# A hybrid decoder step on one core: first convolution taps and weight rounding on ScalarE, two blocks from weights split in place, and the samples' attention reordered

## Chip, cores and metric

One core of one Trainium2 chip runs the whole kernel in one launch. The metric is device time in microseconds (us), the median of repeated runs.

## The reference

One layer of a decoder serves a prompt of 1024 tokens and 8 samples of one token each, with the same weights. What matters here is the part between the first norm and the branch products:

```python
h = rmsnorm(x, p['norm1_g']) * (1 + sc1) + sh1
(z, xs, bm, cm, dtr, q, k, v, qi, ki, wi, gs, ga) = jnp.split(
    h @ p['w_in'], split_points(IN_SPLITS), axis=-1)
xbc, new_conv = causal_conv(jnp.concatenate([xs, bm, cm], axis=-1), conv_state,
                            p['conv_w'], p['conv_b'])
xs, bm, cm = jnp.split(xbc, ...)
y_ssm, new_ssm = ssm_branch(z, xs, bm, cm, dtr, ssm_state, ...)
...
def causal_conv(xbc, conv_state, w, b):
    full = jnp.concatenate([conv_state.astype(xbc.dtype), xbc], axis=1)
    out = sum(full[:, i:i + L] * w[i] for i in range(SSM_CONV)) + b
    return jax.nn.silu(out), full[:, -(SSM_CONV - 1):]
```

So `z` (2048 columns, later through SiLU) and `x`, `B`, `C` (3072 columns) are matrix products of `h` (1032 rows) with `w_in`; `x`, `B`, `C` then go through a depthwise convolution of four taps and SiLU. The samples attend to at most 64 of 257 keys that an index score selects; their keys and values lie in pages of a cache, found through a page table. All is float32, and each large product is made of three passes: weights and activations are each split into a rounded part and a rest, and three of the four products are summed.

## The kernel before

The stages follow each other, each in a block of its own that all engines leave together: first norm, projections, selection with the branch gates, the prompt's attention, **the samples' attention** (`attend_samples`, L1235 on), **the stream** (`stream`, L1653 on), the scan, and the merge with the FFN. The change lies in the two in bold.

**Weights.** `weight_slabs` lists pieces of weights in the order in which they are used. A ring of three slots (`K.ring`, RING = 3) holds them; slab n lies in slot n % 3. A wide slab has 256 columns (1 MB); a narrow one has 128 columns (512 KB) and fills the left half of its slot. `rest_of` is a view of the same memory: for a narrow slab GpSimd writes the rounded weights into the right half and then the rest over the raw weights in the left half, so that it is split in place. Such a slot can't be loaded again before the products with it are done. A wide slab of the stream is split into two other buffers instead, `S.w_hi` and `S.w_lo`, of two slots each (`split_stream_slab`, L1640): GpSimd rounds it (a cast, L1644) and subtracts (L1646).

**The samples' attention.** TensorE's order is written by hand. Between its parts it makes six units of the first two blocks of z (`z_unit`, 24 products each, from two narrow slabs). The chain of the attention itself: pages of index keys are transposed, scored (L1403), VectorE finds the 64 best (L1585 to L1596), pages of keys are transposed (L1412), then come sums for the decays (L1417 to L1419), the transposes of the modulation rows (`modT`, L1424, which wait for the loads of `mod`), the products of queries and keys (L1430), the bias of the selection (L1433), the softmax on VectorE and ScalarE (L1605 to L1611), the gates of the two residuals (`gate`, L1369, which read `mod` too), the transposed probabilities (L1441), the values (L1453, L1455), the heads' transposes (L1462) and the spread of small head vectors (L1468). SyncE's queue issues in its own order: index pages, key pages, the five loads of `mod` (L1319, L1320), a store of prompt rows, value pages, the slabs, and at the end, after the last slab's load, the store of the samples' result `y_s` (L1336). The block ends when that store has landed.

**The stream.** 32 blocks of 128 columns (z and x in the order of `STREAM`), each in three units of 24 products (`unit`, L1840; 344 columns each), 96 units in all, into four PSUM banks. ScalarE empties the banks: `keep_z` (SiLU and a store) or `keep_x` (a copy into `pre`). A unit waits until the bank of the unit four before is empty. VectorE convolves each x block of 1024 tokens (`convolve`, L1974 on): a copy of the last columns (L1987), the first tap with the bias (L1988), three more taps (L1991). ScalarE then applies SiLU and issues the store (`silu`, L1904 to L1908), three units after the block's last. Six convolutions belong to each of four groups; between them VectorE has the samples' own convolution (`sample_conv`) and states (`sample_states`, two for each group), for which GpSimd first spreads and decays (`spread_bc`, L1805, and `decay_states`, L1813). GpSimd's order is fixed too: one slab's split per six units, with the spreads and decays between. The first wide slab is split by ScalarE (L1935) and VectorE (L2075) in two halves, and unit 0 waits for it; before unit 0 TensorE sums the decays of the heads (L1886).

## Time and profile before

The three runs before took 2698.28, 2703.94 and 2705.6 us, median 2703.94. The profiled execution took 2710.51 us, of which 2708.8 are the span from the first instruction to the last.

| What | Value |
|---|---|
| Profiled execution | 2710.51 us (span 2708.8) |
| TensorE busy | 2575.2 us, 95% |
| VectorE, GpSimd, ScalarE busy | 1595.8 (59%), 836.6 (31%), 690.8 us (26%) |
| Mean granted TensorE clock | 0.969 of full speed |
| Samples' attention | 793.5 to 880.6 us |
| Stream | 880.6 to 1301.5 us |

Times in the rows are us from the span's start. A row of a timeline says when the work began, how long it took, engine, line, operation, tile written and tiles read, and in brackets how long the engine stood idle before it and what ended that. A clock of 0.50 is the lower of TensorE's two levels.

### The profile page before, as it was taken

What the parts mean: (1) busy time and instruction counts of PE and PEld (TensorE: products, weight loads), DVE (VectorE), ACT (ScalarE), POOL (GpSimd) and SP (SyncE); (2) the same over time, 40 slices, a digit from 0 to 9 for tenths busy, and PEclk for the clock granted to TensorE, in tenths of its full rate; (3) what the DMA queues carried; (4) which work ended last, traced back from release to release, by engine and by line L of the source; (5) the groups of instructions that cost most, each with busy time, mean ns of one, the idle gap of its engine ahead of it and who ended that gap; (6) DMA issues with size and microseconds to landing.
All of it is one profiled execution on the core that took longest, in us unless ns stands there. A gap on an engine that the chain in (4) does not pass through costs nothing. (4 is left out here: it accounts for less than half of the span.)

```text
span 2708.8 us, 42259 instructions
## 1 busy us (share of the span) xinstructions
PE 2575.2 (95%) x17186; PEld 2332.5 (86%) x17186; DVE 1595.8 (59%) x2707; ACT 690.8 (26%) x1450; POOL 836.6 (31%) x450
## 2 busy tenths in 40 slices
PE   6999999999997989999799899999999999999997
PEld 5998799988885989899566699999989898989895
DVE  5765899975552876683699735555652425242525
ACT  4233211167751211211577410111200000000002
POOL 1221542300010535333365522222432222222223
PEclk8999999989997999999899899999999999999999
DMA  7234365452114643332566444222021202020201
GB/s 240 75 117 133 102 189 174 124 133 79 40 56 95 216 125 121 116 125 87 154 187 189 138 130 151 94 102 63 33 63 32 63 32 63 32 63 32 63 32 63
DMA packets 329672, 279.26 MB, mean 103 GB/s; under 512 B 21782, under 2 KB 302750, under 8 KB 329393
## 3 DMA queue, kind: packets, MB, share of 16 engines
q1 hardware_dynamic: 296646, 211.93, 26.6%
q10 hardware_dynamic: 25456, 56.00, 5.6%
q0 software_dynamic: 7376, 8.61, 1.1%
q8 instruction: 137, 2.24, 0.3%
q14 instruction: 57, 0.47, 0.1%
HBM read 202.12 MB, written 74.50 MB: 102 GB/s over the span
## 5 line engine op out<-in xcount | busy, mean ns | idle before, releaser
L2592 PE MATMUL ps<-h_lo,w_hi 128*128 128x344 f32 x1472 | 471.4, 320 | 2.0 <-POOL h_lo L2869 2.0
L2594 PE MATMUL ps<-h_hi,w_lo 128*128 128x344 f32 x1472 | 470.1, 319 | 0.0
L2593 PE MATMUL ps<-h_hi,w_hi 128*128 128x344 f32 x1472 | 470.0, 319 | 0.0
L2571 POOL CAST w_hi<-ring 128x2048 fp32r<-128x2048 f32 (+1 forms) x50 | 96.6, 1931 | 734.6 <-PE ps L2594 666.0
L2592 PEld LDWEIGHTS ps<-h_lo,w_hi 128*128 128x128 f32 x1472 | 277.2, 188 | 2.5 <-issue 2.2
L2594 PEld LDWEIGHTS ps<-h_hi,w_lo 128*128 128x128 f32 x1472 | 277.2, 188 | 0.0
L2593 PEld LDWEIGHTS ps<-h_hi,w_hi 128*128 128x128 f32 x1472 | 276.7, 188 | 0.3
L2592 PE MATMUL ps<-s_h_lo,s_w_hi 128*128 128x344 f32 x768 | 252.5, 329 | 17.0 <-ACT pre L1931 14.7
L3137 DVE TENSOR_TENSOR ps<-ps,f_silu 128x344 f32<-128x344 f32 x66 | 34.6, 524 | 377.4 <-ACT f_silu L2926 377.4
L2594 PE MATMUL ps<-s_h_hi,s_w_lo 128*128 128x344 f32 x768 | 247.6, 322 | 0.0
L2593 PE MATMUL ps<-s_h_hi,s_w_hi 128*128 128x344 f32 x768 | 247.5, 322 | 0.0
L2573 POOL TENSOR_TENSOR w_lo<-ring,w_hi 128x2048 fp32r<-128x2048 f32 (+1 forms) x50 | 234.0, 4680 | 4.0
L2926 ACT ACTIVATE f_silu<-ps 128x344 f32<-128x344 f32 x66 | 30.2, 458 | 680.0 <-PE ps L2594 680.0
L2592 PE MATMUL ps<-s_h_lo,ring_rests 128*128 128x344 f32 x528 | 172.4, 326 | 2.3 <-POOL ring_rests L759 2.2
L881 DVE TENSOR_SCALAR_CACHE_REDUCE reached<-score,threshold_bits 128x384 uint8<-128x384 f32 (+5 forms) x192 | 171.5, 943 | 2.2
L2594 PE MATMUL ps<-s_h_hi,ring_rests 128*128 128x344 f32 x528 | 170.0, 322 | 0.0
L2593 PE MATMUL ps<-s_h_hi,ring_rests 128*128 128x344 f32 x528 | 169.8, 322 | 0.0
L2592 PEld LDWEIGHTS ps<-s_h_lo,s_w_hi 128*128 128x128 f32 x768 | 146.5, 191 | 19.8 <-ACT pre L1931 15.0
L2592 PE MATMUL ps<-w_lo,hidden 128*128 128x512 f32 x352 | 141.3, 402 | 7.6 <-DVE o_gate L3167 7.6
L2593 PEld LDWEIGHTS ps<-s_h_hi,s_w_hi 128*128 128x128 f32 x768 | 146.4, 191 | 1.9 <-issue 1.9
L2594 PEld LDWEIGHTS ps<-s_h_hi,s_w_lo 128*128 128x128 f32 x768 | 146.2, 190 | 0.0
L2593 PE MATMUL ps<-w_hi,hidden 128*128 128x512 f32 x352 | 139.1, 395 | 0.0
(490 smaller groups left out, 5933.7 us busy)
## 6 DMA issues: line engine op xcount, KB each, us to landing
ring<-in_w_ffn_in SPq DMA_DIRECT2D x44, 512.0 KB, 5.1
ring<-in_w_in SPq DMA_DIRECT2D x20, 1024.0 KB, 5.4
ring<-in_w_ada SPq DMA_DIRECT2D x19, 1024.0 KB, 7.6
ring<-in_w_in SPq DMA_DIRECT2D x30, 512.0 KB, 8.2
s_post<-post ACTq DMA_DIRECT2D x24, 512.0 KB, 2.6
chunk_place<-s_post SPq DMA_DIRECT2D x32, 384.0 KB, 3.8
ring<-in_w_ffn_out SPq DMA_DIRECT2D x10, 1024.0 KB, 5.0
s_sig<-sig ACTq DMA_DIRECT2D x16, 516.0 KB, 6.7
```

The source lines that it names most:

```text
L881: a = v.tensor_scalar(reached[:, at:at + P * (i + 1)], score_of(i), thr_f[:, i:i + 1], None, ALU.is_ge, ALU.add, accum_out=count[:, i:i + 1])
L2571: self.nc.gpsimd.tensor_copy(hi, raw).then_inc(self.hi_done, 1)
L2573: self.nc.gpsimd.tensor_tensor(lo, raw, hi.bitcast(F32), ALU.subtract).then_inc(self.split, 1)
L2592: nc.tensor.matmul(out, ah, bl, start=(i == 0), stop=False)
L2593: nc.tensor.matmul(out, ah, bh, start=False, stop=False)
L2594: mm = nc.tensor.matmul(out, al, bh, start=False, stop=(i == len(terms) - 1))
L2926: nc.scalar.activation(silu[:, i % 2, :], ps[:, 2 * (i % 3), 0:CW], ACT.Silu).then_inc(silu_done, 1)
L3137: v.tensor_tensor(prod, prod, silu[:, i % 2, :], ALU.mult).then_inc(act_done, 1)
```

## The change

In the slabs' list, four blocks of z (not two) become narrow slabs, so that the stream's first two blocks come from slabs that are split in place: one by GpSimd in the prompt's attention (with the first two), one at the end of its work in the samples' attention. The stream's first wide slab is then the one that was second.

In the samples' attention, SyncE issues the loads of `mod` before the key pages from its queue; TensorE makes the `modT` transposes after the transposed probabilities instead of before the queries' products, and the two gates after the values; VectorE's steps on `modT` move along; and the store of `y_s` is issued before the last slab's load. The order of the z products between changes with it.

In the stream, TensorE begins with unit 0 and sums the decays after it; the split by ScalarE and VectorE is gone. ScalarE makes the first tap of each of the 24 convolutions (Identity with a scale and a bias per row) and rounds all 15 wide slabs; GpSimd only subtracts. VectorE makes the other three taps after it. ScalarE rounds slab j + 2 right behind the last bank of slab j, in its program order; it makes a block's first tap right behind the bank copy of its last unit and behind the SiLU of the block before.

```diff
-Z_EARLY = 2
+Z_EARLY, Z_NARROW = 2, 4
...
-    for i in range(Z_EARLY):
+    for i in range(Z_NARROW):
         add("early", (k8(0, P), cols(A["w_in"], C_Z + P * i, P)))
-    for part in STREAM:
+    for part in STREAM[1:]:
...
-            for j in range(Z_EARLY):
+            for j in range(RING):
                 n = K.span["early"][0] + j
                 pool.wait_ge(*ring_landed(K, n))
...
+            pool.wait_ge(pv_ps, 1)
+            n = zfirst + RING
+            pool.wait_ge(*ring_landed(K, n))
+            raw, lo = slab_of(K, n)[:, :, 0:P], rest_of(K, n)
+            nc.gpsimd.tensor_copy(lo[:, :, P:2 * P], raw).then_inc(z_rounded, 1)
+            pool.wait_ge(z_rounded, 1)
+            nc.gpsimd.tensor_tensor(lo[:, :, 0:P], raw, lo[:, :, P:2 * P].bitcast(F32), ALU.subtract)
...
             load_pages(sp, "cache_kidx", ipage, i_in, 5, 11)
+            for q in range(4):
+                sp.dma_start(mod[9 * q:9 * q + 9, :], A["s_mod"][32 * q:32 * q + 9, :]).then_inc(mod_in, 16)
+            sp.dma_start(mod[36:MR, :], A["b_ada"][0, 2 * D:6 * D].partition_broadcast(9)).then_inc(mod_in, 16)
             load_pages(sp, "cache_k", kpage, k2_in, 8, 16)
             for s in K.finished:
                 sp.sem_clear(s)
-            for q in range(4):
-                sp.dma_start(mod[9 * q:9 * q + 9, :], A["s_mod"][32 * q:32 * q + 9, :]).then_inc(mod_in, 16)
-            sp.dma_start(mod[36:MR, :], A["b_ada"][0, 2 * D:6 * D].partition_broadcast(9)).then_inc(mod_in, 16)
...
+            sp.wait_ge(y_done, 1)
+            sp.dma_start(A["s_att"].rearrange("k p n -> p k n")[:, :, SEQ:NT], T.y_s[:]).then_inc(y_out, 16)
             sp.wait_ge(z_sum, Z_EARLY * TC)
             load_z_slab(sp, 1)
-            sp.wait_ge(y_done, 1)
-            sp.dma_start(A["s_att"].rearrange("k p n -> p k n")[:, :, SEQ:NT], T.y_s[:]).then_inc(y_out, 16)
...
             z_unit(3, 4, KB)
-            gate(0)
-            pe.wait_ge(gate_done, 1)
-            gate(1)
-            pe.wait_ge(modT_step, 1)
             pe.wait_ge(diag_done, 1)
...
             mm(ps[0:DEC, 0, 256:256 + P], whoT[:], sdiag[:], start=True, stop=True).then_inc(pe_pT, 1)
-            pe.wait_ge(decays, 3)
-            z_unit(4, 0, 3)
+            pe.wait_ge(mod_in, 80)
+            pe.wait_ge(pick_done, 5)
+            for a, part in enumerate((1, 2)):
+                for k in range(KB):
+                    m = mm(ps[:, 4, (8 * a + k) * 9:(8 * a + k) * 9 + 9], mod[:, D * part + P * k:D * part + P * k + P], pick[:],
+                           start=True, stop=True)
+            m.then_inc(modT_ps, 1)
             pe.wait_ge(pT_done, 1)
...
             m.then_inc(pv_ps, 1)
-            z_unit(4, 3, 5)
+            gate(0)
+            pe.wait_ge(decays, 3)
+            z_unit(4, 0, 2)
             pe.wait_ge(pv_done, 1)
+            pe.wait_ge(modT_step, 1)
...
             m.then_inc(pe_out, 1)
+            pe.wait_ge(gate_done, 1)
+            gate(1)
+            z_unit(4, 2, KB)
             pe.wait_ge(sdec, 1)
...
             m.then_inc(spread_ps, 1)
-            z_unit(4, 5, KB)
             z_unit(5)
...
 def split_stream_slab(K, S, pool, j):
-    n = K.span["g0"][0] + j
-    pool.wait_ge(*ring_landed(K, n))
+    n = K.span["g0"][0] - 1 + j
     raw, hi, lo = K.ring[:, n % RING, :], S.w_hi[:, j % 2, :], S.w_lo[:, j % 2, :]
-    K.nc.gpsimd.tensor_copy(hi, raw).then_inc(K.sw_rounded, 1)
     pool.wait_ge(K.sw_rounded, j)
     K.nc.gpsimd.tensor_tensor(lo, raw, hi.bitcast(F32), ALU.subtract).then_inc(K.sw_split, 1)
...
-                if u % (2 * TC) == 0:
-                    for j in ([0, 1] if u == 0 else [u // (2 * TC) + 1]):
-                        if j + RING < NSLAB:
-                            sp.wait_ge(*((K.sw_split, j) if j else (w0_split, 2)))
-                            load_slab(first + j + RING)
+                if u == 0:
+                    sp.wait_ge(gemm, TC)
+                    load_slab(first + 2)
+                elif u == 2 * TC:
+                    sp.wait_ge(gemm, 2 * TC)
+                    load_slab(first + 3)
+                if u and u % (2 * TC) == 0 and u // (2 * TC) + RING < NSLAB:
+                    sp.wait_ge(K.sw_split, u // (2 * TC))
+                    load_slab(first + u // (2 * TC) + RING)
...
+                w_lo = w
+                if i < 2:
+                    wh = wl = rest_of(K, narrow + i)
+                    w, w_lo = slice(P, 2 * P), slice(0, P)
                 product(nc, ps[:, u % 4, 0:CW], [
-                    (wh[:, k, w], wl[:, k, w], h_hi[:, k, cols], h_lo[:, k, cols]) for k in range(KB)]).then_inc(gemm, 1)
+                    (wh[:, k, w], wl[:, k, w_lo], h_hi[:, k, cols], h_lo[:, k, cols]) for k in range(KB)]).then_inc(gemm, 1)
...
+            def first_tap(q):
+                b = feature(q // FBS, q % FBS)
+                if q < FBS:
+                    act.wait_ge(pre_in[q % NPRE], 16 * (q // NPRE + 1))
+                    if q == 0:
+                        act.wait_ge(conv_zeroed, 1)
+                else:
+                    act.wait_ge(pre_done, TC * (q - FBS) + TC)
+                if q >= NPOST:
+                    act.wait_ge(post_out[q % NPOST], 16 * (q // NPOST))
+                a.activation(post[:, q % NPOST, :], pre[:, q % NPRE, 0:SEQ], ACT.Identity, bias=K.vecs[:, 96 + b:97 + b],
+                             scale=K.vecs[:, b:b + 1]).then_inc(conv_first, 1)
+
+            def round_slab(j):
+                act.wait_ge(*ring_landed(K, first + j))
+                a.copy(S.w_hi[:, j % 2, :], K.ring[:, (first + j) % RING, :]).then_inc(K.sw_rounded, 1)
+
+            for q in range(NPOST):
+                first_tap(q)
+            round_slab(1)
+            first_silu = [2, 3, 4, 6, 7, 9]
             for u in range(NU + 7):
...
+                if u in (4, 5, 7):
+                    first_tap(NPOST + (4, 5, 7).index(u))
+                if u % (2 * TC) == 2 * TC - 1 and (u + 1) // (2 * TC) + 1 < NSLAB:
+                    round_slab((u + 1) // (2 * TC) + 1)
                 for (g, f), end in last_unit.items():
                     if u == end + 3:
                         silu(FBS * g + f)
+                    if u == end:
+                        first_tap(FBS * g + f)
...
-                link(v.tensor_scalar(to, src[:, 0:SEQ], K.vecs[:, b:b + 1], K.vecs[:, 96 + b:97 + b], ALU.mult, ALU.add),
-                     conv_step, nconv)
+                dve.wait_ge(conv_first, q + 1)
...
-            for i, half in enumerate((slice(0, SLAB // 2), slice(SLAB // 2, SLAB))):
-                dve.wait_ge(w0_rounded, i + 1)
-                v.tensor_tensor(S.w_lo[:, 0, half], K.ring[:, first % RING, half], S.w_hi[:, 0, half].bitcast(F32),
-                                ALU.subtract).then_inc(w0_split, 1)
+            convolve(0, 0)
             dve.wait_ge(acs_ps, 1)
...
-            for f in range(FBS):
+            for f in range(1, FBS):
                 convolve(0, f)
```

## Rows read from the trace of the kernel before

**Rows 1.** TensorE's waits, 790 to 1310: total us, times, longest.

```profile
PE ps L2592 <- ACT pre L1931: 14.7, 2, 9.0
...
PE ps L1886 <- PEq L1238: 8.5, 1, 8.5
...
PE ps L1424 <- DMA mod<-in_b_ada: 3.9, 1, 3.9
PE ps L2592 <- DVE s_w_lo L2075: 2.3, 1, 2.3
...
PE ps L1369 <- ACT mod L1514: 1.1, 1, 1.1
```

**Rows 2.** Timeline of TensorE, 780 to 900: start, us, work, idle before and releaser.

```profile
825.31 6.99 PE L1424 MATMUL ps<-mod_pick,mod 45*128 45x9 f32 x32 [3.94 <-DMA mod<-in_b_ada]
832.24 10.21 PE L1430 MATMUL ps<-skT,sqx 128*128 128x257 f32 x32
...
859.94 4.95 PE L1468 MATMUL ps<-spread,mod 32*128 32x17 f32 x32
...
871.87 0.31 PE L1351 MATMUL ps<-s_h_hi,ring_rests 128*128 128x344 f32 x1
880.67 3.59 PE L1886 MATMUL ps<-le,s_dta 128*32 128x128 f32 x16 [8.48 <-PEq L1238]
```

**Rows 3.** Waits of SyncE's own DMA queue, 870 to 1310: total us, times, longest.

```profile
SPq L1238 <- DMA s_att<-y_s: 6.9, 1, 6.9
```

**Rows 4.** Busy time per stretch: engines (instructions), clock share, DMA share, GB/s.

```profile
834.00:838.00 4.00, 4.00 (x11) 3.08 (x11) 0.00 (x0) 0.00 (x0) 0.00 (x0) 0.50 0.39 76
838.00:842.00 4.00, 4.00 (x19) 3.48 (x18) 0.00 (x0) 0.00 (x0) 0.00 (x0) 0.96 0.02 4
...
900.00:950.00 50.00, 50.00 (x317) 48.71 (x317) 38.18 (x36) 12.72 (x25) 26.01 (x13) 1.00 0.61 203
```

**Rows 5.** Timeline of SyncE's DMA issues, 780 to 930.

```profile
802.05 8.12 SPq L1294 DMA_DIRECT2D kv_page<-in_cache_k  x8
813.63 1.49 SPq L1319 DMA_DIRECT2D mod<-s_mod  x4
...
872.66 0.58 SPq L1336 DMA_DIRECT2D s_att<-y_s  x1
```

**Rows 6.** Timeline of VectorE, 780 to 905: the samples' softmax.

```profile
843.11 0.43 DVE L1605 COPY sprob<-ps 128x257 f32<-128x257 f32 x1 [9.96 <-PE ps L1433]
...
845.44 0.29 DVE L1611 TENSOR_SCALAR sdiag<-ident,sprob 128x128 f32<-128x128 f32 x1
```

**Rows 7.** Timeline of ScalarE, 872 to 1310.

```profile
872.77 0.35 ACTq L1484 DMA_DIRECT2D s_z<-v  x1
880.64 2.00 ACT L1935 CAST s_w_hi<-ring 128x1024 fp32r<-128x1024 f32 x2 [7.90 <-PEq L1238]
...
994.17 1.06 ACT L1906 ACTIVATE post<-post 128x1024 f32<-128x1024 f32 x1 [21.28 <-DVE post L1991]
...
1002.98 0.45 ACT L1931 COPY pre<-ps 128x344 f32<-128x344 f32 x1 [1.28 <-PE ps L2594]
```

**Rows 8.** Timeline of VectorE, 872 to 1310: the convolution.

```profile
888.92 0.80 DVE L1988 TENSOR_SCALAR post<-pre,vecs 128x1024 f32<-128x1024 f32 x1
889.75 3.92 DVE L1991 SCALAR_TENSOR_TENSOR post<-pre,vecs,post 128x1024 f32<-128x1024 f32 x3
...
986.06 8.08 DVE L1991 SCALAR_TENSOR_TENSOR post<-pre,vecs,post 128x1024 f32<-128x1024 f32 x3
```

**Rows 9.** Timeline of GpSimd, 872 to 1310.

```profile
897.65 5.46 POOL L1646 TENSOR_TENSOR s_w_lo<-ring,s_w_hi 128x2048 fp32r<-128x2048 f32 x1
...
967.04 6.06 POOL L1813 TENSOR_TENSOR stt<-stt,s_hx 128x512 f32<-128x512 f32 x4
983.55 1.92 POOL L1644 CAST s_w_hi<-ring 128x2048 fp32r<-128x2048 f32 x1 [10.45 <-PE ps L2594]
985.55 4.86 POOL L1646 TENSOR_TENSOR s_w_lo<-ring,s_w_hi 128x2048 fp32r<-128x2048 f32 x1
```

More of the change, by code:

```diff
@@ L1419, in _ @@
             mm(ps[:, 7, 0:NC], K.ones[:], dta, start=True, stop=True).then_inc(sums, 1)
-            pe.wait_ge(mod_in, 80)
-            pe.wait_ge(pick_done, 5)
-            for a, part in enumerate((1, 2)):
-                for k in range(KB):
-                    m = mm(ps[:, 4, (8 * a + k) * 9:(8 * a + k) * 9 + 9], mod[:, D * part + P * k:D * part + P * k + P], pick[:],
-                           start=True, stop=True)
-            m.then_inc(modT_ps, 1)
             pe.wait_ge(key_moved, DEC)
@@ L1614, in _ @@
             v.tensor_copy(spT[:].rearrange("p j h -> p (j h)"), ps[:, 0, 0:NPAGE * P]).then_inc(pT_done, 1)
+            dve.wait_ge(modT_ps, 1)
+            v.tensor_copy(K.modT[:, 2:4].rearrange("p a k s -> p (a k s)"), ps[:, 4, 0:144]).then_inc(modT_step, 1)
+            dve.wait_ge(modT_step, 1)
+            sc = K.modT[:, 3, :, :]
+            v.tensor_scalar(sc, sc, 1.0, None, ALU.add).then_inc(modT_step, 1)
+            dve.wait_ge(modT_step, 2)
+            v.tensor_tensor(sc, sc, K.vecs[:, 128:136].unsqueeze(2).to_broadcast([P, KB, 9]), ALU.mult)
             dve.wait_ge(pv_ps, 1)
@@ L1654, in stream @@
     nc, A, ps = K.nc, K.A, K.ps
-    first = K.span["g0"][0]
+    first = K.span["g0"][0] - 1
+    narrow = K.span["early"][0] + Z_EARLY
     PW = CONV - 1 + NT
@@ L1841, in unit @@
                 i, c = u // TC, u % TC
-                if u % (2 * TC) == 0:
-                    pe.wait_ge(*((K.sw_split, i // 2) if u else (w0_split, 2)))
+                if u and u % (2 * TC) == 0:
+                    pe.wait_ge(K.sw_split, i // 2)
                 if u >= 4:
@@ L1883, in sum_sample_squares @@
                 a.then_inc(yss_ps, 1)
-            for c in range(TT):
-                a = mm(ps[0:HEADS, 4 + c // 4, P * (c % 4):P * (c % 4) + P], S.dta[:, c, :], K.le[:], start=True, stop=True)
-            a.then_inc(acs_ps, 1)
             for u in range(NU + 6):
@@ L1890, in _ @@
                     unit(u)
+                if u == 0:
+                    for c in range(TT):
+                        a = mm(ps[0:HEADS, 4 + c // 4, P * (c % 4):P * (c % 4) + P], S.dta[:, c, :], K.le[:], start=True, stop=True)
+                    a.then_inc(acs_ps, 1)
                 for g in range(GROUPS):
@@ L1931, in keep_x @@
                 a.copy(pre[:, q % NPRE, CONV - 1 + CW * c:CONV - 1 + CW * c + CW], ps[:, u % 4, 0:CW]).then_inc(pre_done, 1)
-            act.wait_ge(*ring_landed(K, first))
-            for half in (slice(0, SLAB // 2), slice(SLAB // 2, SLAB)):
-                a.copy(S.w_hi[:, 0, half], K.ring[:, first % RING, half]).then_inc(w0_rounded, 1)
-            first_silu = [3, 4, 6, 8, 9, 11]
+            def first_tap(q):
[17 more added lines that the diff above has]
+            first_silu = [2, 3, 4, 6, 7, 9]
             for u in range(NU + 7):
```

22 lines of the change are left out of this document (5 added, 17 removed).

## The prediction

> **What bounds the kernel now.** The page's shares say only that TensorE is busy for 95% of the span. Where it stands still is asked of its waits over the two changed stages [rows 1]: behind ScalarE's bank copies 14.7 us (two waits, one of 9.0), at the first stage's end 8.5, behind the load of `mod` 3.9, behind the first slab's split 2.3, behind a gate's copy 1.1. Next, TensorE's own timeline places them [rows 2]: `modT` begins at 825.31 after 3.94 us idle, the last z product ends at 872.2, and the stream's first work starts at 880.67 after 8.48. SyncE's waits say what that end is: 6.9 us for the landing of `s_att<-y_s` [rows 3]. Last, short stretches show a cost that no wait shows: 11 of the queries' products in 4 us at clock 0.50 (the lower level) and 19 at 0.96 [rows 4].
>
> For the 9.0 us the releaser leads back: the bank copy stood in ScalarE behind a SiLU that waited 21.28 us for VectorE's convolution [rows 7]. In that convolution three taps took 8.08 us, where they take 3.92 elsewhere [rows 8]; GpSimd's cast (1.92) and subtraction (4.86) of a slab ran in just these microseconds [rows 9]. So VectorE is the late one, and GpSimd's slab work makes it later.
>
> **The samples' attention.** (a) `mod` is used later, when its loads are long in: 3.94 us go [rows 2].
>
> (b) Between the gates now stand z products and transposes, so the first gate's copy is covered: 1.1 go [rows 1].
>
> (c) Clock. At the full level the queries' products take 4/19 = 0.21 us each [rows 4], 32 of them 6.7; they took 10.21 [rows 2]: 3.5 lost today. The 32 `modT` products took 6.99, the 32 like ones of the spread 4.95 [rows 2]: 2.0 more if they run as those. The queries' products now directly follow dense work; `modT` follows a wait for the softmax. I take 3.5 and half of the 2.0, 4.5. Bounds: 0, and 7.6, if the 33 z products that today fill the 7.3 us after the spread ran at 50/317 = 0.158 each [rows 2, 4], 2.1 less, too.
>
> (d) New: the transposed probabilities wait for the softmax, 843.11 to 845.73, 2.6 us [rows 6]; half a z unit, 12 x 0.158 = 1.9, covers it: 0.7 lost.
>
> (e) New: the key pages are issued behind `mod`'s five loads, 1.49 us for four of them, so 1.8 later, and their own issue takes 8.12 [rows 5]. `mod` was used 11.7 us after its issue (813.63 to 825.31) [rows 2, 5]; if the pages wait for all of that, they come 10 late. Range 0 to 10; I take 1.0, near the shift of the issue, since some of it is covered by the index scores ahead, and since `mod` had the prompt's store, a 1 MB load and the value pages for company, which it now precedes. SyncE's later issues move by the same 1.8; the value pages have the softmax, the transposes and `modT` as cover, over 8 us.
>
> Sum of (a) to (e): 3.94 + 1.1 + 4.5 - 0.7 - 1.0 = 7.8, so the last z product ends at about 864.
>
> (f) The end. Of the 8.48 us there remains what hangs on the last z unit: its SiLU and the issue of the store, done at 873.12 [rows 7], 0.9 after that product, and some 0.5 for all engines to leave. The `y_s` store is now issued with six eighths of a z unit, the spread and a whole unit still to come: 18 x 0.158 + 4.95 + 3.8 = 11.6 us [rows 2, 4], against the 7.5 that it needs today, behind the load (872.66 to the end) [rows 2, 5]; the second gate's store goes ahead of it, which eats some of this. So 7.1 go. The 1 MB load that was ahead of it is late next: the stream's first wide slab lands some microseconds into the stream. The two narrow slabs that GpSimd splits in addition lie beside the prompt's attention and beside the gates: nothing, and up to 2 if VectorE's head copies wait for it.
>
> Samples' attention: 14.9. Bounds: 14.9 - 9 - 4.5 = 1.4, and 14.9 + 3.1 + 1 = 19.
>
> **The stream.** (g) Its start. Today come 3.59 us of decay sums at half pace, then the wait of 2.3 [rows 1, 2], then units of 24 products, 24 x 0.158 = 3.79 each [rows 4]. Now unit 0 begins at once and the sums follow it. The wait goes in any case: 2.3. If TensorE comes with its full clock, because it stood for 1.4 us and not 8.48, the sums take 1.8 less and unit 0 loses nothing to the clock (the unit after the 9.0 lost 2.8, below; half of that, 1.4): 5.5. Against it: slab 1's rest must be there by unit 6, 3.79 + 1.8 + 5 x 3.79 = 24.5 us into the stage. Today the like subtraction ends at 903.11 [rows 9], 22.5 in; GpSimd's cast of 1.9 ahead of it goes, but GpSimd reaches it only after VectorE's decay rows have been stored, and these ended at 888.92 - 880.67 = 8.2 today [rows 2, 8]. Now a convolution precedes them: its input, queued behind the slab's load, lands after 3 to 7.5 (what `y_s` took behind that load), the tap takes 1.1, three taps 3.9, the rows two more of 1.3: 10.6 to 15.1, so 2.4 to 6.9 later. The rest is there at 23 to 27.5, I take 25, and the gain 5.0; bounds 2 and 5.5.
>
> (h) The 9.0. GpSimd's order up to the second half of the samples' states stays (a subtraction, then the decay of 6.06 [rows 9]); with less of VectorE in its way I let it end 1.7 earlier, as 5.46 and 4.86 for one and the same subtraction show what company costs. Then comes the decisive convolution, 983.55 to 994.14 today, 10.6 [rows 8, 9]. Its slab's rounding now stands in ScalarE behind the very SiLU that waits for this convolution, so neither cast nor subtraction can meet it, and the first tap is done: 3.9 and 0.2 for the column copy, 6.5 less. Added in ScalarE is the next block's first tap ahead of the bank copy: bounded by the SiLU on the same 1024 columns, 1.06, and the rounding of 2048, 2.0 [rows 7]; I take 1.1, near the former. The wait becomes 9.0 - 1.7 - 6.5 + 1.1 = 1.9, and 3 with about 1 for the taps that queue behind SiLUs in the six convolutions before. After the 9.0 the next unit lost 2.8 to the clock: TensorE's last product before the copy of 1002.98 came 6.7 after the 996.2 at which it resumed [rows 7], not 3.9 after; of that I leave 0.5. So 11.8 become 3.5: 8.3 gained, bounds 0 (the decay still decides) and 11.8.
>
> (i) The other 5.7 of the 14.7 [rows 1]. Here VectorE is led by TensorE's spread, the reload of the states and GpSimd's decay, and the subtraction stays. The first tap, 0.8, goes; 1.1 comes with the next tap in ScalarE; and the rounding, behind ScalarE's bank copy and store, ends about 0.7 after the time at which GpSimd's cast did: 1 lost, bounds 2 lost and 3 gained.
>
> Elsewhere 15 roundings of 2.0 and 24 taps of 1.1, 56 us of ScalarE in a stage of 421, cost only where a bank copy stands behind them for longer than four banks last, 3 x 3.79 = 11 us: nothing. Stream: 5.0 + 8.3 - 1 = 12.3.
>
> A page of the Trainium skill speaks against the taps: "ScalarE: Activation LUTs", section "Rules for kernel authors", advises VectorE, not ScalarE, for additions and multiplications. By it, 24 taps at 1.1 instead of 0.80 would cost 7 us and the sum below would be 20; the trace has ScalarE free where VectorE is awaited [rows 7], so I don't subtract it.
>
> **Sum.** 14.9 + 12.3 = 27.2 from the profiled execution's 2710.51: 2683. The median of the runs is 6.6 lower than that execution; the same gain from 2703.94 gives **2677**.
>
> **Rivals.**
> *Key pages late.* For: 11.7 us from issue to use of `mod` [rows 2, 5]. Against: the company that it no longer has. At 9 of the 10 us, 8 more than I took: 2685. The Trainium skill's "DMA: Bandwidth & Descriptors", section "Two DMAs through the same engine are not ordered", says that descriptors in one queue of one engine start in order, which is this mechanism.
>
> *The decay still decides.* For: GpSimd's 6.06 ends before VectorE may begin its states [rows 9]. Against: what follows it is unblocked. (h) gives nothing: 2685. With late pages too: 2693.
>
> *Full clock in the samples' attention.* For: less idle time. Against: `modT` still follows a wait. 3.1 in (c) and 1 in (e) more: 2673.
>
> *Slower: a chain between ScalarE and VectorE.* SiLU, the store's issue, the next first tap and three taps in turn: 1.06 + 0.5 + 1.1 + 4.1 = 6.8 us for a block, and 11.7 where a subtraction of 4.86 falls in [rows 7 to 9]. TensorE gives a block 3 x 3.79 = 11.4. One slab comes to two blocks, so the mean is 9.2, and it holds. It decides where the mean passes 11.4; at 14 (a slow tap of 2.0, and subtraction and decays in each) the 18 blocks cost 18 x 2.6 = 47, against 14.9 + 5.0: 2703.94 + 27 = 2731.
>
> *The change doesn't do what it says:* VectorE waits for ScalarE's taps as long as it made them, and the pages take what `mod` gave; about (f) is left, 7: 2697.
>
> **Chances.** Forecast 0.55, pages late 0.14, decay 0.12, both 0.05, full clock 0.06, chain 0.04, no gain 0.04. A measurement of this kernel tells 0.3%, 8 us, from no change. Same: the no gain and a little of "both", 0.06. Slower: the chain, and 0.01 for what I don't see, 0.05. Faster: 0.89. The forecast's own range is 2670 to 2684; up to 2692 takes in the rivals but the last two, down to 2666 the better ends of (c), (h) and (i).
>
> **What will show it.** Right: no wait for `mod` ahead of the queries' products; the stream's first product about 15 us earlier, and within 2 us of the last z product; no cast of a wide slab on GpSimd; the wait of 9.0 down to about 3; that of 5.7 still there. Wrong: the key transposes waiting for `kv_page`; a wait of over 3 us for slab 1's subtraction; ScalarE waiting for the stores of `post`; x blocks of more than 11.4 throughout.

## The result: half of the forecast gain

The changed kernel took 2690.23 us in the median of six runs (2685.93 to 2695.35), the kernel before 2704.11 in six: a ratio of 0.995 with an interval of 0.9937 to 0.9963, 13.9 us saved. The forecast was 2677, a gain of 27 us, with a range of its own of 2670 to 2684. Timed again beside three other kernels (the last group below) it took 2691.73 against 2704.05, 12.3 us less.

The profiled execution took 2688.17 us (span 2686.5), 22.3 less than that of the kernel before. Of these, 6.2 lie ahead of the samples' attention (its first z product begins at 787.40 instead of 793.58), where the change only adds one split on GpSimd; in the twelve executions profiled below the same product begins anywhere from 786.7 to 794.3, so the 6.2 are not put down to the change. Each stage is measured from its own start: the samples' attention from its first z product to the end of its last, the stage's end from there to the stream's first product, the stream from there to the first transpose of the scan.

| us, read from TensorE's timeline | before | changed | difference | forecast |
|---|---|---|---|---|
| samples' attention | 78.6 | 79.4 | +0.8 | -7.8 |
| its end | 8.5 | 1.4 | -7.1 | -7.1 |
| stream | 424.7 | 415.5 | -9.2 | -12.3 |
| sum | 511.8 | 496.3 | -15.5 | -27.2 |

TensorE's waits of the changed kernel, over both stages (total us, times, longest):

```profile
PE ps L2620 <- ACT pre L1944: 7.3, 2, 5.9
PE ps L1894 <- DVE ysq L2094: 7.0, 2, 5.4
PE ps L1420 <- DMA kv_page<-in_cache_k: 5.1, 1, 5.1
PE ps L2301 <- DMA chunk_place<-s_post: 5.0, 1, 5.0
...
PE ps L2620 <- POOL s_w_lo L1651: 2.8, 1, 2.8
...
PE ps L2620 <- PEq L1238: 1.4, 1, 1.4
...
PE ps L1438 <- DVE sdiag L1611: 0.6, 1, 0.6
```

Against [rows 1]: the waits for `mod` (3.9), for the first slab's split by VectorE (2.3) and for the gate's copy (1.1) are gone, the stage's end is down from 8.5 to 1.4, the bank copies from 14.7 to 7.3. New are 5.1 us for the key pages, 2.8 for GpSimd's split of the first wide slab, and 0.6 for the softmax. SyncE's 6.9 us for the store of `y_s` [rows 3] are gone too: it no longer stands behind a slab's load. Two waits at the stream's end stay: the longer one for the samples' squares (`ysq`, 5.7 before and 5.4 now) and the one of the scan's first transpose (5.2 and 5.0).

TensorE's timeline of the changed kernel (start, us, work, idle before and releaser):

```profile
814.67 3.33 PE L1420 MATMUL ps<-ident,kv_page 128*128 128x128 f32 x16 [5.11 <-DMA kv_page<-in_cache_k]
...
821.84 7.12 PE L1431 MATMUL ps<-skT,sqx 128*128 128x257 f32 x32
...
832.99 5.63 PE L1444 MATMUL ps<-mod_pick,mod 45*128 45x9 f32 x32
838.54 1.93 PE L1457 MATMUL ps<-kv_page,spT 128*32 128x256 f32 x16
840.41 1.08 PE L1455 MATMUL ps<-v,snew 8*32 8x256 f32 x8
...
844.29 3.58 PE L1377 MATMUL ps<-mod,mod_pick 45*9 45x512 f32 x4
...
868.16 0.40 PE L2620 MATMUL ps<-s_h_lo,ring_rests 128*128 128x344 f32 x1 [1.40 <-PEq L1238]
...
895.95 0.66 PE L2620 MATMUL ps<-s_h_lo,s_w_hi 128*128 128x344 f32 x1 [2.85 <-POOL s_w_lo L1651]
```

The queries' products take 7.12 us, where they took 10.21 [rows 2]: that gain came. But the values, two such pairs of rows, now take 5.74, where they took 3.24, and the first gate 3.58. The busy time of short stretches (engines with their instructions, clock share, DMA share, GB/s) says why:

```profile
832.00:836.00 4.00, 3.70 (x25) 3.31 (x25) 0.86 (x3) 0.00 (x0) 0.00 (x0) 0.81 0.01 4
836.00:840.00 4.00, 4.00 (x29) 3.11 (x28) 0.74 (x3) 0.00 (x0) 0.00 (x0) 0.50 0.17 33
840.00:844.00 4.00, 4.00 (x40) 0.99 (x32) 0.00 (x0) 0.00 (x0) 0.00 (x0) 0.50 0.09 33
```

The clock falls to its lower level while the 32 narrow products of `modT` run (0.81 over the first stretch means 1.5 us at 0.50, so from about 834.5 on), and stays there for what follows. Before, `modT` stood ahead of the queries' products and these paid [rows 4]; now the values and the first gate do. In the kernel before, though, the level had fallen ahead of `modT`:

```profile
822.00:826.00 4.00, 0.69 (x4) 0.69 (x4) 2.95 (x9) 1.00 (x5) 1.65 (x4) 0.84 0.90 163
```

A mean of 0.84 over these four microseconds means 1.3 us at 0.50, and TensorE worked only in the last 0.69 of them, from 825.31 on [rows 2]. So there the level fell in the wait for `mod`, which is gone; in the changed kernel it falls under `modT` without such a wait.

In the stream, GpSimd's timeline up to unit 6, and what VectorE did in those microseconds:

```profile
883.92 0.57 POOL L1802 DMA_DIRECT2D s_acs<-acs_rows  x1 [6.53 <-DVE acs_rows L2109]
890.17 1.15 POOL L1806 DMA_DIRECT2D segw<-s_acs  x2 [5.68 <-DMA s_acs<-acs_rows]
891.34 4.55 POOL L1651 TENSOR_TENSOR s_w_lo<-ring,s_w_hi 128x2048 fp32r<-128x2048 f32 x1
```

```profile
891.35 4.58 DVE L2019 COPY tail<-pre 128x11 f32<-128x11 f32 x1
```

ScalarE had rounded that slab by 880.8, but GpSimd reached it at 891.34, behind the store and reload of the decay rows. It was done at 895.89, 27.7 us into the stage, and unit 6 waited. Beside it a copy of eleven columns took VectorE 4.58 us.

At the later stalls, the decisive convolution and TensorE (units 25 and 46):

```profile
968.51 3.92 DVE L2022 SCALAR_TENSOR_TENSOR post<-pre,vecs,post 128x1024 f32<-128x1024 f32 x3
```

```profile
975.60 0.43 PE L2620 MATMUL ps<-s_h_lo,s_w_hi 128*128 128x344 f32 x1 [1.43 <-ACT pre L1944]
...
1062.40 1.16 PE L1894 MATMUL ps<-ysq,ones 128*128 128x8 f32 x8 [1.66 <-DVE ysq L2094]
1069.43 0.66 PE L2620 MATMUL ps<-s_h_lo,s_w_hi 128*128 128x344 f32 x1 [5.87 <-ACT pre L1944]
```

The three taps that took 8.08 us [rows 8] take 3.92, and the 9.0 us ahead of unit 25 are 1.43. The other stall, 5.7 before, is 5.87, with 1.66 ahead of it.

### The profile page after: what moved, and what is told of

Read it like the earlier page. It is cut to its first block and busy times, and to the rows that moved or that the text cites. A ratio compares the mean times of both kernels' runs of the same rounds, so it can differ in the third digit from the quotient of the medians.

```text
span 2686.5 us, 42251 instructions
## 1 busy us (share of the span) xinstructions
PE 2565.4 (95%) x17186; PEld 2322.5 (86%) x17186; DVE 1548.3 (58%) x2681; ACT 744.1 (28%) x1487; POOL 804.7 (30%) x439
## 5 line engine op out<-in xcount | busy, mean ns | idle before, releaser
L2620 PE MATMUL ps<-s_h_lo,s_w_hi 128*128 128x344 f32 x720 | 236.1, 328 | 10.1 <-ACT pre L1944 7.3
L2622 PE MATMUL ps<-s_h_hi,s_w_lo 128*128 128x344 f32 x720 | 231.3, 321 | 0.0
L2621 PE MATMUL ps<-s_h_hi,s_w_hi 128*128 128x344 f32 x720 | 231.2, 321 | 0.0
L2620 PE MATMUL ps<-s_h_lo,ring_rests 128*128 128x344 f32 x576 | 186.3, 324 | 3.9 <-POOL ring_rests L759 2.5
L2622 PE MATMUL ps<-s_h_hi,ring_rests 128*128 128x344 f32 x576 | 183.9, 319 | 0.0
L2621 PE MATMUL ps<-s_h_hi,ring_rests 128*128 128x344 f32 x576 | 183.6, 319 | 0.0
L2620 PEld LDWEIGHTS ps<-s_h_lo,s_w_hi 128*128 128x128 f32 x720 | 136.5, 190 | 12.8 <-ACT pre L1944 7.7
L2621 PE MATMUL ps<-w_hi,hidden 128*128 128x512 f32 x352 | 139.1, 395 | 0.0
L2622 PE MATMUL ps<-w_hi,hidden 128*128 128x512 f32 x352 | 139.0, 395 | 0.0
L2621 PEld LDWEIGHTS ps<-s_h_hi,s_w_hi 128*128 128x128 f32 x720 | 136.6, 190 | 1.9 <-issue 1.9
```

Of the source, the lines that this page charges most:

```text
L2620: nc.tensor.matmul(out, ah, bl, start=(i == 0), stop=False)
L2621: nc.tensor.matmul(out, ah, bh, start=False, stop=False)
L2622: mm = nc.tensor.matmul(out, al, bh, start=False, stop=(i == len(terms) - 1))
```

## The experiments

All times are medians. The kernels were timed in three groups, each with its own runs of the kernel before, so kernels of different groups are compared by what they save against it (the changed kernel saves 13.9, and 12.3 in the last group). The intervals of the ratios to before reach 4 to 6 us to either side, so a difference of a few us between two kernels rests on their traces. Stages are measured as above, each in one profiled execution. A stream in which nothing was altered took 413.2 to 416.4 us in seven executions.

| kernel | us | before in its group | saved | samples' attention | end | stream |
|---|---|---|---|---|---|---|
| key pages first | 2686.92 | 2706.50 | 19.6 | 76.3 | 1.4 | 415.7 |
| subtraction first | 2688.39 | 2706.50 | 18.1 | 81.1 | 1.4 | 410.2 |
| taps on VectorE | 2694.53 | 2706.50 | 12.0 | 74.8 | 1.4 | 418.0 |
| rounding on GpSimd | 2703.67 | 2706.50 | 2.8 | 81.3 | 1.4 | 425.5 |
| values first | 2688.31 | 2703.84 | 15.5 | 80.0 | 1.4 | 415.5 |
| interleaved | 2699.79 | 2703.84 | 4.1 | 85.1 | 1.4 | 413.2 |
| convolution early | 2685.95 | 2703.84 | 17.9 | 83.1 | 1.4 | 409.4 |
| old orders | 2694.01 | 2703.84 | 9.8 | 75.2 | 8.6 | 414.0 |
| store alone | 2686.08 | 2704.05 | 18.0 | 75.3 | 1.4 | 413.7 |
| three moves | 2672.28 | 2704.05 | 31.8 | 74.2 | 1.4 | 404.6 |
| old inside, two moves | 2674.97 | 2704.05 | 29.1 | 70.3 | 1.4 | 401.9 |
| changed kernel again | 2691.73 | 2704.05 | 12.3 | 81.5 | 1.4 | 416.4 |

**Key pages first.**

```diff
+            load_pages(sp, "cache_k", kpage, k2_in, 8, 16)
             for q in range(4):
                 sp.dma_start(mod[9 * q:9 * q + 9, :], ...).then_inc(mod_in, 16)
             sp.dma_start(mod[36:MR, :], ...).then_inc(mod_in, 16)
-            load_pages(sp, "cache_k", kpage, k2_in, 8, 16)
```

> The changed kernel with one move: SyncE issues the key pages ahead of the five loads of mod again; everything else stays. Theory A (the loads of mod ahead of the key pages in SyncE's queue make the pages late): the 5.1 us wait of the first key transpose for kv_page falls to about 0.5, the transposes take 5.0 again instead of 5.9, and the samples' attention is 5 to 6 us shorter, about 2685 in all. The modulation rows, used 25 us after the pages since the change, are not waited for (0 us). Rival B (the pages are late because of all the traffic in these microseconds, whichever is issued first): the wait stays above 3 us, the total within 2 us of the changed kernel's 2690. Rival C (mod is then late in its new place): a wait of 2 us or more ahead of its transposes and no gain.

The wait fell to 1.1, the transposes took 4.95 us again, `mod` was not waited for, and 19.6 us were saved (ratio to before 0.9919, interval 0.99 to 0.9939), 6 to 7 more than by the changed kernel. The samples' attention took 76.3, 3.1 and 5.2 less than in the changed kernel's two profiled executions. Theory A. The DMA issues around it (issuing engine, count, KB each, median us to landing), first of the changed kernel, then with the pages first:

```profile
kv_page<-in_cache_k POOLq DMA_DIRECT2D x8, 128.0 KB, 7.7
kv_page<-in_cache_k SPq DMA_DIRECT2D x8, 128.0 KB, 8.6
```

```profile
kv_page<-in_cache_k POOLq DMA_DIRECT2D x8, 128.0 KB, 3.0
kv_page<-in_cache_k SPq DMA_DIRECT2D x8, 128.0 KB, 3.0
```

GpSimd's pages, in another queue, were nearly as late as SyncE's: the loads of `mod` delay the pages of both queues and not only what stands behind them in their own. The Trainium skill's page "DMA: Bandwidth & Descriptors", section "Issuing engines are not separate DMA queues", states that DMAs of the scalar, sync and gpsimd engines run on the same 16 DMA engines and interleave; the two pairs of rows agree.

**Subtraction first.**

```diff
+            split_stream_slab(K, S, pool, 1)
             pool.wait_ge(acs_done, 2)
             pool.dma_start(A["s_acs"]..., acs[:]).then_inc(acs_out, 16)
...
-                if j + 1 < NSLAB:
+                if j and j + 1 < NSLAB:
                     split_stream_slab(K, S, pool, j + 1)
```

> The changed kernel with one move: GpSimd subtracts the stream's first wide slab before it stores and reloads the decay rows, not after. Theory A (unit 6 stood for GpSimd's place in line, behind VectorE's decay rows and their store): the wait of 2.85 us for the split ahead of unit 6 goes, and with it the 1.6 us that unit 6 lost to the lower clock; unit 12 starts 4.5 us earlier, counted from the stream's first product, and the total is about 2686. Rival B (given back): the gain is lost again at unit 25, whose bank copy waits for VectorE's convolution; its idle time grows from 1.4 to about 5.9 and the total stays at 2690. Rival C (the subtraction meets VectorE's first convolution, which gets slower by 4 us, and the first banks with it): TensorE waits elsewhere before unit 12.

GpSimd's timeline:

```profile
889.76 4.84 POOL L1651 TENSOR_TENSOR s_w_lo<-ring,s_w_hi 128x2048 fp32r<-128x2048 f32 x1 [3.51 <-ACT s_w_hi L1962]
894.55 0.57 POOL L1803 DMA_DIRECT2D s_acs<-acs_rows  x1
```

The split now waits only for ScalarE's rounding. The wait at unit 6 is gone and so is that unit's loss to the clock; the stream took 410.2 us, 5.3 less. Unit 25 still waited 1.43: nothing was given back. Theory A. It saves 18.1 us (ratio 0.993, interval 0.9909 to 0.9951), 4 to 6 more than the changed kernel.

**First taps on VectorE.** (ScalarE's `first_tap` calls go; `convolve` makes the tap.)

```diff
-                dve.wait_ge(conv_first, q + 1)
+                if q >= NPOST:
+                    dve.wait_ge(post_out[q % NPOST], 16 * (q // NPOST))
+                link(v.tensor_scalar(to, src[:, 0:SEQ], K.vecs[:, b:b + 1], K.vecs[:, 96 + b:97 + b], ALU.mult, ALU.add),
+                     conv_step, nconv)
```

> The changed kernel with the 24 first taps back on VectorE; ScalarE keeps the rounding. It tells which half of the change took away the 9.0 us stall at unit 25. Theory A (the cast and subtraction on GpSimd were the larger part: in the kernel before three taps took 8.08 and the first 2.40 while they ran, against 3.92 and 0.80): without the first taps on ScalarE the idle time ahead of unit 25 grows by 1 to 2 us only, from 1.4 to about 3, that of unit 46 shrinks by about 0.5, and the total is 2690 to 2694. Rival B (the first tap was the larger part): the idle time of unit 25 goes back above 6 us and the total to 2698 or more. Rival C (the taps on ScalarE cost as much there as they spare on VectorE): no difference, or faster by some us.

The decisive convolution on VectorE:

```profile
967.77 0.81 DVE L2004 TENSOR_SCALAR post<-pre,vecs 128x1024 f32<-128x1024 f32 x1
968.61 3.93 DVE L2007 SCALAR_TENSOR_TENSOR post<-pre,vecs,post 128x1024 f32<-128x1024 f32 x3
```

With no slab work on GpSimd beside it the tap takes 0.81 and the wait ahead of unit 25 is 1.9, not 1.4: rival B falls, the taps are the small part. The stream took 2.5 us more than the changed kernel's, 1.1 of it because unit 6 lost more to the clock. The 12.0 us saved (ratio 0.9958, interval 0.9942 to 0.9975) can't be told from the changed kernel's 13.9 and 12.3, and the wait grew by 0.5 where theory A had 1 to 2. So rival C is not excluded, and that the taps' move gains anything is not shown.

**Rounding on GpSimd.** (ScalarE's `round_slab` goes.)

```diff
+    pool.wait_ge(*ring_landed(K, n))
     raw, hi, lo = ...
+    K.nc.gpsimd.tensor_copy(hi, raw).then_inc(K.sw_rounded, 1)
     pool.wait_ge(K.sw_rounded, j)
...
                 if j + 1 < NSLAB:
+                    if j:
+                        pool.wait_ge(gemm, 2 * TC * j)
                     split_stream_slab(K, S, pool, j + 1)
```

> The changed kernel with the 15 roundings back on GpSimd (a cast ahead of each subtraction, started as before as soon as the units allow it); ScalarE keeps the first taps. Theory A (the rounding behind ScalarE's SiLU is what keeps GpSimd's work out of the decisive convolution): three taps of the convolution before unit 25 take about 8 us again, the idle time ahead of unit 25 goes from 1.4 to 6 us or more, and the total to 2696 or more. Rival B (the first tap on ScalarE did most of it): idle time ahead of unit 25 below 3.5 us, total below 2694. Either way the wait at unit 6 grows by up to 1.9 us, the cast that is added ahead of the first subtraction, if GpSimd makes it in its old place behind the decay rows.

GpSimd's timeline, and the decisive convolution on VectorE in the same microseconds:

```profile
975.88 2.62 POOL L1651 CAST s_w_hi<-ring 128x2048 fp32r<-128x2048 f32 x1 [10.93 <-PE ps L2619]
978.59 5.35 POOL L1653 TENSOR_TENSOR s_w_lo<-ring,s_w_hi 128x2048 fp32r<-128x2048 f32 x1
```

```profile
975.46 9.56 DVE L2019 SCALAR_TENSOR_TENSOR post<-pre,vecs,post 128x1024 f32<-128x1024 f32 x3
```

Three taps take 9.56 us, TensorE waits 8.6 for the bank copy again and 5.0 at unit 6, and the stream is as long as before the change (425.5). It saves 2.8 us (ratio 0.9991, interval 0.9978 to 1.0004), 10 to 11 less than the changed kernel: theory A. The move of the rounding carries the gain ahead of unit 25. The Trainium skill's page "SBUF — State Buffer", section "Who interferes with whom", says that a VectorE instruction with two inputs in SBUF contends with a GpSimd instruction that reads SBUF. The taps read two SBUF tiles, and the 3.92 and 9.56 us agree.

**Values first.** (The seven lines of `modT` move behind the values; VectorE copies the values' sums before its steps on `modT`.)

```diff
-            pe.wait_ge(mod_in, 80)
-            pe.wait_ge(pick_done, 5)
...
-            m.then_inc(modT_ps, 1)
             pe.wait_ge(pT_done, 1)
...
             m.then_inc(pv_ps, 1)
+            pe.wait_ge(mod_in, 80)
+            pe.wait_ge(pick_done, 5)
...
+            m.then_inc(modT_ps, 1)
             gate(0)
```

> The changed kernel with the 32 transposes of the modulation rows (modT, 9 columns each) moved behind the values; nothing else moves (VectorE's steps on them move along). Theory A (the lower clock in the samples' attention is what the narrow modT products leave behind, and the values, 5.74 us in each execution so far against 3.24 in the kernel before, pay for it since the change): the values take 3.2 to 3.5 us, about 1 us of waiting for the copy of the transposed probabilities comes ahead of them, and the first gate, now right behind modT, still takes about 3.5. Net 1.5 us, about 2688. Rival B (the clock falls in this stretch whatever runs in it, since it follows the waits for pages and softmax): the values still take about 5.7 us. Rival C (it follows the values themselves): values full, gate full, 2 us more gained.

TensorE's timeline:

```profile
834.61 1.07 PE L1450 MATMUL ps<-kv_page,spT 128*32 128x256 f32 x16 [0.70 <-DVE spT L1614]
...
837.74 4.86 PE L1456 MATMUL ps<-mod_pick,mod 45*128 45x9 f32 x32
842.53 3.58 PE L1377 MATMUL ps<-mod,mod_pick 45*9 45x512 f32 x4
...
848.92 3.58 PE L1377 MATMUL ps<-mod,mod_pick 45*9 45x512 f32 x4
```

The values, now right behind two short waits (0.63 and 0.70), ran at the full level (3.13 us for the whole), and the gate behind `modT` at the lower one. So in this place it is the products of `modT` that bring the lower level, as theory A has it, and rivals B and C fall. The wait for `mod` in the kernel before shows that they are not its only cause. The stage was no shorter (80.0): the second gate took 3.58 as well, where it took 2.32 in the changed kernel. What one piece of work is spared the next one pays. The 15.5 us saved can't be told from the changed kernel's.

**Interleaved.**

```diff
+            pe.wait_ge(decays, 3)
+            for k in range(KB):
+                for a, part in enumerate((1, 2)):
                     m = mm(ps[:, 4, (8 * a + k) * 9:...], mod[...], pick[:], start=True, stop=True)
+                if k == KB - 1:
+                    m.then_inc(modT_ps, 1)
+                z_unit(4, k, k + 1)
...
+                if b % 4 == 3:
+                    z_unit(5, 4 + b // 4, 5 + b // 4)
```

> The changed kernel with the narrow products mixed with dense ones: behind each two modT transposes stand three products of z's fifth unit (all of that unit's 24), and behind each four of the spread's products three of its sixth; the parts of the fifth unit that stood between the gates and the heads' transposes are taken by the sixth. As much work as before. Theory A (narrow products on their own cost the clock): the values take about 3.3 us, the gates 1.9 each, and the z products after the spread run at 0.16 each instead of 0.29; 2.5 + 2 + 2 = 6 us less in the samples' attention, about 2684 in all; less z cover is left between the gate and the heads' transposes, which may cost up to 1. Rival B (the clock is lost to the waits, not to the narrow products): no change of these durations, total within 2 us of 2690.

```profile
831.00:837.00 6.00, 5.70 (x25) 4.36 (x25) 0.86 (x3) 0.00 (x0) 0.00 (x0) 0.72 0.01 3
837.00:843.00 6.00, 6.00 (x22) 5.12 (x21) 0.00 (x0) 0.00 (x0) 0.00 (x0) 0.50 0.00 0
843.00:849.00 6.00, 6.00 (x32) 4.04 (x31) 0.74 (x3) 0.00 (x0) 0.00 (x0) 0.50 0.18 44
```

Theory A falls: it is worse. The clock fell in the second group of the mixture with `modT`, after three dense products, and stayed low through the rest of it; now the dense products pay too, at 0.29 us each instead of 0.16, then the values and the gate (5.75 and 3.51). That these last two did not change is what rival B had; its total, within 2 us of 2690, did not come. The stage took 85.1 us. 4.1 were saved, in runs from 2686 to 2707; the profiled one, at 2687.51, was among the fastest, so what the slower ones lost is not seen. Dense products between narrow ones did not hold the clock, nor bring it back.

**Convolution early.**

```diff
             sample_states(1, 0)
+            convolve(2, 0)
             sample_states(1, 1)
             sample_skip(1)
             sample_z(1)
-            for f in range(2):
-                convolve(2, f)
+            convolve(2, 1)
```

> The changed kernel with VectorE's convolution of the third group's first block moved ahead of the second half of the second group's sample states, that is into the 10.4 us in which VectorE waits for GpSimd's decay of these states. Theory A (the stall at unit 46, 8.7 us of which 1.6 stand behind the samples' squares and 5.9 behind a bank copy, is ScalarE standing behind a SiLU for this convolution, which VectorE could have made 22 us earlier): the 5.9 and the 1.9 us of lower clock after it go, about 7.5 us, to about 2682; the 1.6 stays. Rival B (the next wait in the chain, the second block's convolution or the slab's split, ends nearly as late): less than 3 us gained. Rival C (the convolution meets GpSimd's work there and pushes the states back): the squares are later by up to 4 and the gain is below 4.

VectorE's timeline:

```profile
1043.72 3.92 DVE L2022 SCALAR_TENSOR_TENSOR post<-pre,vecs,post 128x1024 f32<-128x1024 f32 x3
1054.54 1.29 DVE L2066 TENSOR_TENSOR stmp<-ps,xdt_s 128x512 f32<-128x512 f32 x2 [6.91 <-POOL stt L1823]
```

VectorE waits 6.91 for the decay and not 10.4, because the convolution lies in that wait. The 5.9 us of bank copy are gone, the 1.7 for the squares stay; the stream took 409.4, 6.1 less, where 7.5 were expected: 1.6 of lower clock stay behind the squares. The ratio is 0.9934 (0.9916 to 0.9952). Theory A, with less than it forecast.

**Old orders**, then **store alone**. The first is the samples' attention in the order of the kernel before (its code for SyncE, TensorE and VectorE, with GpSimd's extra split); the second is that with two statements exchanged:

```diff
+            sp.wait_ge(y_done, 1)
+            sp.dma_start(A["s_att"]..., T.y_s[:]).then_inc(y_out, 16)
             sp.wait_ge(z_sum, Z_EARLY * TC)
             load_z_slab(sp, 1)
-            sp.wait_ge(y_done, 1)
-            sp.dma_start(A["s_att"]..., T.y_s[:]).then_inc(y_out, 16)
```

> The samples' attention in the order of the kernel before (loads of mod behind the key pages, modT before the queries' products, the gates between, the store of y_s behind the slab's load), the stream as changed. It measures what the change's first half is worth. By the traces so far: the wait for kv_page goes back to about 0.5 (5 gained), the wait for mod of 3.9 and the gate's of 1.1 come back, and 8.5 us stand again at the stage's end instead of 1.4. Theory A (only the store's move pays, the rest cancels): the samples' attention up to its last z product takes 76 to 81 us as in the changed kernel, the end costs 7 us more, the stream's decay sums and unit 0 lose another 2 to the clock, total about 2698. Rival B (the reordering inside pays as predicted, hidden by chance in the profiled execution): 2705 or more. Rival C (the reordering inside costs): 2694 or less.

> The samples' attention in the order of the kernel before, but with the store of y_s issued ahead of the last slab's load, as the change has it; the stream as changed. Against the kernel with the old order throughout (2694 us, stage end 8.6 us) only the store moves. Theory A (of the change's first half the store's move alone pays, and the reordering inside costs 2 to 4 us, through late key pages and lower clock behind modT): the stage's end is 1.4 us, the samples' attention up to its last z product 75 to 79 us, and the total 2685 to 2688, 2 to 5 below the changed kernel. Rival B (the reordering inside is worth something and the executions profiled so far hide it): the total is 2691 or more, above the changed kernel's.

TensorE's waits, first with the old orders, then with the early store:

```profile
PE ps L2621 <- PEq L1238: 8.6, 1, 8.6
PE ps L1432 <- DMA mod<-in_b_ada: 4.0, 1, 4.0
...
PE ps L1377 <- ACT mod L1522: 1.1, 1, 1.1
```

```profile
PE ps L1432 <- DMA mod<-in_b_ada: 3.9, 1, 3.9
PE ps L2621 <- PEq L1238: 1.4, 1, 1.4
...
PE ps L1377 <- ACT mod L1522: 1.1, 1, 1.1
```

9.8 and 18.0 us saved. The first is less slow than its theory A had it (4 below its 2698), at the edge of its rival C (2694). The second has all of the end's 7 us and still the old waits, and is 5.6 below the changed kernel of its own group (2691.73; ratios to before 0.9932 and 0.9958, with intervals of 0.9917 to 0.9947 and 0.9943 to 0.9972, which overlap). Over the profiled executions the old inside took 78.6, 75.2, 75.3 and 70.3 us, mean 74.9, and the new one 79.4, 81.1, 74.8, 81.3, 83.1 and 81.5, mean 80.2. So of the change's first half the store's move pays, and the reordering inside, with the late pages, costs about 5, at a mean granted clock of 0.78 against 0.84 in these executions.

**Three moves together, and the old inside with two of them.** The first is key pages first, subtraction first and convolution early in one; the second takes the old inside with the early store, and the two moves in the stream.

> The changed kernel with three moves that each paid alone: key pages issued ahead of mod, the first wide slab's subtraction ahead of the decay rows' store, the third group's first convolution ahead of the states. Theory A (the three gains lie in different places and add): samples' attention 76 to 78 us, stream 415.5 - 5.3 - 6.2 = 404, no wait of over 3 us in either but the 5 at the scan's start, total about 2675. Rival B (one takes the other's cover: an earlier stream meets a later decay or split at unit 25 or 46): stream 407 or more, total 2680 or more.

> The old order inside the samples' attention with the early store of y_s, and in the stream the two moves (subtraction before the decay rows' store, the convolution before the states). Beside the kernel with three moves it says which inside of the samples' attention is the better one when all else is equal. Theory A (the old one loses 4 us to mod and 1 to a gate, the new one loses 1 to the pages, and the clock costs the new one more, by 2 to 4 us): the two are within 3 us of each other, 2673 to 2678. Rival B (the new order without late pages is clearly better): this one is slower by over 3 us.

2672.28 us (ratio 0.9874, interval 0.986 to 0.9889) and 2674.97 (0.9895, 0.9878 to 0.9912). Theory A in both, and the gains add: the stream took 404.6 and 401.9. Of TensorE's waits in these stages there remain, with the three moves (of over 1 us):

```profile
PE ps L1895 <- DVE ysq L2095: 7.1, 2, 5.4
PE ps L2302 <- DMA chunk_place<-s_post: 5.1, 1, 5.1
PE ps L2621 <- ACT pre L1945: 1.4, 1, 1.4
PE ps L2621 <- PEq L1238: 1.4, 1, 1.4
```

Both beat both kernels, by 32 and 29 us and by 19 and 17. The first two are those at the stream's end that the change left as they were. Between the two insides no difference can be told once the pages are not late: the profiled executions, 2679.71 and 2667.79, were the slowest and the fastest of their four, so their stages can't decide it.

**The changed kernel again.**

> The changed kernel itself again, on the same chip as the three others, so that they can be set against it and not only against the kernel before. Both theories: 2688 to 2692; the samples' attention up to its last z product anywhere from 75 to 83 us, by the clock behind modT, with the wait for kv_page at 5 to 6.5.

The samples' attention took 81.5 us, and the wait for the pages 7.7, above the 6.5 that was named.

## Why the forecast missed, step by step

Right in kind and size: (a) the 3.9 for `mod` and (b) the 1.1 for the gate went, (d) the softmax cost 0.62 where 0.7 was forecast, (f) the end gave 7.1 of 7.1.

**(e) failed by its size**: 1.0 forecast, 4.6 measured in the profiled execution (5.11 against 0.47 before), waits of 4.9 to 7.7 in the eight executions with that order of loads. The step counted by how much SyncE's issue of the pages shifts, and argued that `mod` would land sooner without company. It left out that `mod` is company for the pages, those of GpSimd's queue too. Key pages first shows it. The rival "key pages late", with 0.14, had the late pages, but by the order in one queue, which does not reach GpSimd's.

**(c) failed below its lower bound**: 4.5 gained was forecast, 0 at worst. What is left of the +0.8 after (a), (b), (d) and (e) is 0.77 + 3.94 + 1.09 - 0.62 - 4.64 = 0.5 lost. The queries' products gained 3.1 and `modT` 1.4, together the 4.5 that was worked out, the transposed probabilities 0.5, the spread and the later z products 0.4; against them the values lost 2.5, the first unit of z 1.2, the key transposes, now behind a wait, 0.9, the gates 0.8 and the heads' transposes 0.5. The first unit's 1.2 stand ahead of all that moved, and that unit took from 4.0 to 6.8 us over the fourteen executions: chance. Without them 0.7 of the 4.5 are left. The step priced the work that the lower clock was to leave and not the work that it would reach. Values first shows that the narrow `modT` products, in their new place, bring it to what stands behind them. How much an execution pays is not settled: one order of this stage took from 74.8 to 83.1 us, at a mean granted clock of 0.84 and 0.75, while the wait for the pages was 6.1 and 6.6.

**(g) failed below its lower bound**: 5.0 forecast, bounds 2 and 5.5, 0.6 measured. Up to unit 1 the stream had gained 5.3; then unit 6 waited, and gave back 4.7. The wait was seen, and its latest time (27.5 us into the stage) was about right, 27.7; but 25, the middle of its own 23 to 27.5, went into the sum and left only 0.5 to pay. The chain took its late end: the convolution's input came 7.0 after the start (3 to 7.5 were named), the decay rows were done at 15.4, and their store took 5.7 to land where it took 4.2 before. Subtraction first takes this wait away. And the lower clock after a wait, 1.6 us in unit 6, which (h) counts for unit 25, was not counted here.

(h) was right and came out larger: 10.2 instead of 8.3. GpSimd's decay ended 2.0 earlier (1.7 forecast), the convolution lost 6.6 (6.5), the added tap took 1.24 (1.1); the allowances for taps in line and for clock were not needed. (i) had the right sign and was too small: 2.1 lost, 1 forecast. The decay was 0.5 later against TensorE's units, a subtraction met the sum of states (5.65 us) and cost 1.2, ScalarE's next tap ahead of the bank copy 1.15, the missing first tap gave back 0.8.

Sum: 15.5 of 27.2, of which (c) and (e) miss 8.6 and (g) 4.4; (h) gave 1.9 more and (i) 1.1 less. The forecast's sign and the stream's main mechanism held; its size did not. No rival had these three together, so that the measured 2690 lies between rivals priced at 2685 and 2693 is chance. Of the prediction's own signs of being wrong, the key transposes waiting for `kv_page` came (5.11), and the wait for slab 1's subtraction stayed just under the 3 us that it named (2.85). Of the other rivals, the decay does not decide (the wait at unit 25 is 1.43), the samples' attention is not at the full clock, and no chain between ScalarE and VectorE slows the stream.

## What to carry to other kernels

When a load moves ahead of another, price it by what it does to the other transfers in flight with it, whichever engine issued them, not by the shift of its own queue's issues. When work that brings the lower clock is moved, charge the loss to what stands behind its new place; it is moved, not removed, unless a run shows otherwise. And where a chain's end is seen but its time is a range, the sum should carry the late end's cost together with the clock that a stall takes.

## What was not expected of the hardware

TensorE can be busy all the time and still be at the lower level: in the interleaved kernel, where narrow products alternate with dense ones, it was busy for 6.00 of 6.00 us at a clock of 0.50. One order of one stage took from 74.8 to 83.1 us in six executions, at a mean clock of 0.84 and 0.75. And a copy of eleven columns took 4.58 us beside a subtraction of 4.55 on GpSimd, against 0.17 without one.
